# V pages of a paged cache issued from GpSimd's queue instead of SyncE's

## The edit

The V pages move from SyncE's list of instructions to GpSimd's, which reads each page number by itself and waits for `s_zvv` as before. SyncE keeps the K pages, in the same order, and reads the page number ahead of the wait for the buffer. GpSimd's loads of the first two gate rows, which stood ahead, now stand among the V pages, before the last sixteen.

```diff
@@ -703,35 +703,19 @@
             sp.wait_ge(s_wo, 1)
             sp.wait_ge(s_pg, 16)
 
-            def page_load(n, src, dst, landed):
+            def k_page(n):
                 i = page_index(n)
                 page = sp.value_load(pg[0:1, i:i + 1], min_val=0, max_val=sbk.shape[1] - 1)
-                sp.dma_start(dst, src[0, bass.ds(page, 1)].rearrange("o t h d -> (o t) (h d)")).then_inc(landed, 16)
-
-            def k_page(n):
                 if n >= KR:
                     sp.wait_ge(s_bkt, n - KR + 1)
-                page_load(n, sbk, kpg[:, n % KR, :], s_kp[n % KR])
-
-            def v_page(n):
-                if n >= VR:
-                    sp.wait_ge(s_zvv, n - VR + 1)
-                page_load(n, sbv, vpg[n % VR], s_vp[n % VR // 2])
-
-            for n in range(KR):
+                sp.dma_start(kpg[:, n % KR, :], sbk[0, bass.ds(page, 1)].rearrange("o t h d -> (o t) (h d)")
+                             ).then_inc(s_kp[n % KR], 16)
+
+            for n in range(8):
                 k_page(n)
-            for n in range(4):
-                v_page(n)
-                k_page(KR + n)
-            for n in range(4, 8):
-                v_page(n)
             sp.wait_ge(s_wo, 2)
             for n in range(8, NPG):
                 k_page(n)
-                if n >= 16:
-                    v_page(n - 8)
-            for n in range(NPG - 8, NPG):
-                v_page(n)
             sp.wait_ge(s_bkt, NPG)
             def branch_weights(i):
                 sp.dma_start(br[:, i, 0:512].rearrange("p (k n) -> p k n", k=2), cols(w_ba, i * SLOTW, SLOTW, 2)).then_inc(s_br[i], 16)
@@ -946,6 +930,7 @@
                 gp.wait_ge(s_spill[b], 16 * max(spill_count(k) for k in spilled if staged_no[k] % 2 == b))
                 gp.wait_ge(s_kout[b], rows_stored(row_units[-2 + b]))
             gp.wait_ge(s_ws, 2 * NW)
+            gp.wait_ge(s_pg, 16)
             gp.dma_start(qbT, qk_rows[0].rearrange("j p t -> p j t")).then_inc(s_qkl, 16)
             gp.dma_start(kbT, qk_rows[1].rearrange("j p t -> p j t")).then_inc(s_qkl, 16)
             gp.wait_ge(s_out, 16 * V_ROW_STORES)
@@ -953,13 +938,28 @@
             gp.wait_ge(s_wo, 2)
             gp.dma_start(vb[0:NEWK, TT - 1, :], s_sbv[0].rearrange("b j h d -> (b j) (h d)")).then_inc(s_vgl, 16)
             gp.wait_ge(s_woe, 2)
-            for i in range(KT):
-                if i >= 2:
-                    gp.wait_ge(s_ml, i - 1)
-                for j in range(2):
-                    gp.dma_start(sg[:, i % 2, j, :], gate_rows[j, i]).then_inc(s_gl[i % 2], 16)
-                if i == 2:
-                    gp.dma_start(gain, norm_cross[0:1, :].to_broadcast([P, D])).then_inc(s_vgl, 16)
+            def gate_rows_in(rows_now):
+                for i in rows_now:
+                    if i >= 2:
+                        gp.wait_ge(s_ml, i - 1)
+                    for j in range(2):
+                        gp.dma_start(sg[:, i % 2, j, :], gate_rows[j, i]).then_inc(s_gl[i % 2], 16)
+                    if i == 2:
+                        gp.dma_start(gain, norm_cross[0:1, :].to_broadcast([P, D])).then_inc(s_vgl, 16)
+
+            def v_page(n):
+                i = page_index(n)
+                page = gp.value_load(pg[0:1, i:i + 1], min_val=0, max_val=sbv.shape[1] - 1)
+                if n >= VR:
+                    gp.wait_ge(s_zvv, n - VR + 1)
+                gp.dma_start(vpg[n % VR], sbv[0, bass.ds(page, 1)].rearrange("o t h d -> (o t) (h d)")
+                             ).then_inc(s_vp[n % VR // 2], 16)
+
+            for n in range(NPG):
+                if n == NPG - VR:
+                    gate_rows_in(range(2))
+                v_page(n)
+            gate_rows_in(range(2, KT))
             gp.wait_ge(s_hn, row_at[("cross", TT - 1)] + 1)
             gp.dma_start(gain, norm_mlp[0:1, :].to_broadcast([P, D])).then_inc(s_vgl, 16)
             gp.wait_ge(s_hn, row_at[("mlp", TT - 2)] + 1)
```

## The program it belongs to

```python
k_past = cache_sb_k[layer][page_table].reshape(n_dec, past, SB_HEADS, HEAD_DIM)
v_past = cache_sb_v[layer][page_table].reshape(n_dec, past, SB_HEADS, HEAD_DIM)
...
# z = q.k / sqrt(d) + bias; beta = sigmoid(z)
log_1mb = jnp.where(causal, jax.nn.log_sigmoid(-z), 0.0)
suffix = lax.cumsum(log_1mb, axis=3, reverse=True) - log_1mb
a = jnp.where(causal, jnp.exp(jax.nn.log_sigmoid(z) + suffix), 0.0)
return jnp.einsum('bhqk,bkhd->bqhd', a.astype(v.dtype), v)
```

## Where the time went without the edit

| | |
|---|---|
| time, median of 3 runs | 2265.84 us (2265.22 to 2272.82) |
| the profiled execution: its time, its span | 2263.14 us, 2261.1 us |
| mean granted TensorE clock | 0.975 |
| TensorE busy, share of the span | 93% |
| VectorE, ScalarE, GpSimd busy | 40%, 27%, 5% |
| chain that ended last: TensorE, landings of DMA, of these `in_cache_sb_k` | 85%, 4%, 2% |
| K pages: loads, size, median from issue to landing | 128, 256 KB, 3.0 us |
| V pages: loads, size, median from issue to landing | 128, 256 KB, 3.0 us |
| gate rows loaded by GpSimd: loads, size, median to landing | 16, 544 KB, 4.7 us |

### One profiled run, no edit

One profiled execution on the slowest core, in us unless ns is written; L12 is line 12 of the kernel. 1 busy time (PEld: TensorE's weight loads), 2 busy tenths in 40 slices (PEclk: granted clock), 3 DMA queues, 4 the chain that ended last, 5 costly groups with the idle time before them and its releaser, 6 DMA issues.

```text
span 2261.1 us, 32891 instructions
## 1 busy us (share of the span) xinstructions
PE 2098.7 (93%) x13864; PEld 1785.1 (79%) x13864; DVE 915.3 (40%) x1148; ACT 599.6 (27%) x953; POOL 101.9 (5%) x180
## 2 busy tenths in 40 slices
PE   6999999999986689899999996799999999999998
PEld 6999999999964566566666763488889998889996
DVE  6121112111116837867652214624444334444336
ACT  5311111111150246555410223422111112111113
POOL 3120001001020000000010000000000000000000
PEclk9999999999998889999999997999999999999999
DMA  6777773212195357777633022011111111111102
GB/s 211 256 251 265 238 256 112 67 40 66 55 320 203 137 159 232 231 231 230 211 127 136 19 94 75 1 47 38 38 56 46 48 38 38 39 55 49 45 19 79
DMA packets 146132, 274.63 MB, mean 121 GB/s; under 512 B 10921, under 2 KB 83394, under 8 KB 145218
## 3 DMA queue, kind: packets, MB, share of 16 engines
q1 hardware_dynamic: 129874, 181.50, 25.5%
q10 hardware_dynamic: 2656, 46.80, 6.1%
q0 software_dynamic: 13456, 44.23, 5.8%
HBM read 244.72 MB, written 73.77 MB: 141 GB/s over the span
## 4 chain that ended last, share of the span: by engine, by line
PE 85%; DVE 5%; DMA 4%; issue 2%; SPq 2%; ACT 2%; PEldq 0%; ACTq 0%; PEld 0%; DVEq 0%
PE psum L1676 17%; PE psum L1009 13%; PE psum L1013 13%; PE psum L1011 13%; PE psum L990 5%; DMA RA<-in_cache_sb_k 2%; PE psum L1514 2%; PE psum L1432 1%; PE psum L1359 1%; PE psum L1360 1%; PE psum L1361 1%; PE psum L1542 1%; PE psum L1570 1%; PE psum L1466 1%; PE psum L1059 1%
## 5 line engine op out<-in xcount | busy, mean ns | idle before, releaser
L1009 PE MATMUL psum<-h0H,w0H 128*128 128x368 f32 (+1 forms) x1080 | 239.0, 330 | 1.7 <-DVE w0L L2296 1.7
L1013 PE MATMUL psum<-h0H,w0L 128*128 128x368 f32 (+1 forms) x1080 | 237.1, 328 | 0.0
L1011 PE MATMUL psum<-h0L,w0H 128*128 128x368 f32 (+1 forms) x1080 | 237.1, 328 | 0.0
L2599 DVE TENSOR_TENSOR xt<-psum,xt 128x1024 f32<-128x1024 f32 x144 | 176.2, 1224 | 138.7 <-PE psum L1676 138.7
L1009 PEld LDWEIGHTS psum<-h0H,w0H 128*128 128x128 f32 x1080 | 184.5, 188 | 2.0 <-DVE w0L L2296 2.0
L1011 PEld LDWEIGHTS psum<-h0L,w0H 128*128 128x128 f32 x1080 | 185.6, 188 | 0.0
L1013 PEld LDWEIGHTS psum<-h0H,w0L 128*128 128x128 f32 x1080 | 185.6, 188 | 0.0
L1676 PE MATMUL psum<-wH,hidH 128*128 128x512 f32 (+1 forms) x576 | 177.8, 390 | 0.0
L1676 PE MATMUL psum<-wH,hidL 128*128 128x512 f32 (+1 forms) x576 | 177.7, 390 | 0.0
L1676 PE MATMUL psum<-wL,hidH 128*128 128x512 f32 (+1 forms) x576 | 177.3, 389 | 0.0
L2296 DVE TENSOR_TENSOR w0L<-RA,w0H 128x1024 fp32r<-128x1024 f32 x46 | 56.4, 1225 | 278.9 <-ACT w0H L1727 278.8
(11 more groups left out here) (300 smaller groups left out, 2879.3 us busy)
## 6 DMA issues: line engine op xcount, KB each, us to landing
RA<-in_cache_sb_k SPq DMA_DIRECT2D x128, 256.0 KB, 3.0
RA<-in_cache_sb_v SPq DMA_DIRECT2D x128, 256.0 KB, 3.0
RA<-in_w_in SPq DMA_DIRECT2D x46, 512.0 KB, 6.1
PA<-in_w_up SPq DMA_DIRECT2D x16, 1024.0 KB, 5.3
PA<-in_w_down SPq DMA_DIRECT2D x16, 1024.0 KB, 4.9
out<-in_cache_win_k ACTq DMA_DIRECT2D x8, 2040.0 KB, 9.2
out<-in_cache_win_v ACTq DMA_DIRECT2D x8, 2040.0 KB, 15.0
RA<-in_cache_win_k SPq DMA_DIRECT2D x26, 512.0 KB, 6.8
```

The lines of the kernel that those rows point to most:

```text
L1009: pe.matmul(out, wh, rhs_high[:, k, a:b], start=(k == 0), stop=False)
L1011: pe.matmul(out, wh, rhs_low[:, k, a:b], start=False, stop=False)
L1013: last = pe.matmul(out, wl, rhs_high[:, k, a:b], start=False, stop=(k == len(high) - 1))
L2599: nc.vector.tensor_tensor(xt[0:n, t, :], psum[0:n, at:at + 1024], xt[0:n, t, :], ALU.add).then_inc(s_ev, 1)
```

## On the chip

Run time went down by 0.64%.

The changed kernel takes 2251.70 us (median of 8 runs, 2245.24 to 2255.88) beside 2265.89 us before (8 runs, 2262.20 to 2272.82): ratio 0.9936, 95% interval 0.9920 to 0.9952, 14.2 us less.

A forecast was written before the change was run, and what follows sets the result against it. SyncE's issuing of K and V pages, not the transfer, was taken to pace the stick-breaking stage; 14 of 17.7 us of K-page waits won, 2265.8 - 14 = 2252 us, range 2244 to 2264.

The forecast's parts named there:

- the terms of the sum: Time forecast: 2265.8 us before, less 14 us won of 17.7 us TensorE idleness ended by K pages, gives 2252.
- issue, not transfer, paces the stage: Stick-breaking stage: SyncE needs 17.8 us to issue a step's 16 pages, TensorE about 18.2; transfers run at 231 GB/s.
- SyncE alone with K at 8.9 us a step: SyncE's halved list in the stick-breaking stage: eight K pages at 1.11 us each need 8.9 us a step.
- GpSimd at an estimated 1.3 us a V page: GpSimd's V loads: 0.54 us a load plus 0.77 for the page number, 10.5 us a step, which fits.
- Its list was free: GpSimd in the stick-breaking stage was said to have nothing else to do.
- The gain, put at 14 us out of 17.7 us of waits for K: TensorE's stick-breaking stage: 14 us won, the remainder lost to more eviction waits and V pages sharing the engines.
- evictions: ScalarE's evictions ended 7.2 us of TensorE's idle time; expected to end a few more waits once K came early.
- the clock: TensorE's granted clock, 0.99 in the stage's steady part; the forecast sum has no term for it.
- the strongest way to slower: V bursts lengthen K landing beyond a ring of four: 1 us more in each of 16 steps, 2282 us; slower 0.10.
- the gate rows' leaving the start of the stage helps the first K pages: Start of the stick-breaking stage: four loads of gate rows leave it, helping the first K pages a little.
- nothing later takes the gain back: Stages behind stick-breaking: all wait for TensorE, so the gain, taken as 14 us, reaches the end.

## Looking back

### Why the prediction was right

The main cause: before, SyncE issued K and V pages in one list at 1.11 us each, about half of it reading the page number, so K pages came 2.22 us apart, eight of them in 17.8 us, and TensorE, which needs 16.8 us for such a step (268.95 us of busy time after, in 16 steps), waited for them. With V taken off the list K pages can come 1.11 us apart, and the stage shortens from 305.7 to 291.1 us. That it is the issuing, and neither the second queue nor the transfers, is shown by three runs: with one queue and one reading per page for K and V together the kernel took 2251.75 us, as fast as the changed one with 2251.70; with the changed kernel's K pages slowed to 2.19 us by two useless readings it took 2270.84 us, no faster than the kernel before; with the rest of the change and V still on SyncE it took 2270.75 us, slowed in part by gate rows that load beside the pages. The kernel before took 2267.34 us beside these three.

- Time: 2252 us was forecast, 2251.70 measured. That it came within 0.3 us is partly luck, since the terms of the sum were off, as told below.
- That issue, not transfer, paces the stage: right. The rate was 229 GB/s before and 242 after in the main part of the stage, and the kernel with one queue and one reading per page moved the pages at 240 GB/s. The comparison given for it was loose, though: 17.8 us of issuing was set against the 18.2 us that a step took, waits included, and by these two the list fits. TensorE's own busy time is the one to set beside it: 17.1 us a step before (273.45 in 16), 16.8 after.
- SyncE alone with K at 8.9 us a step: right, 1.11 us a page, and it then waits 153 us for TensorE to free buffers, where it waited 33 before, 26 of either at the stage's start. The Trainium skill, "DMA: Bandwidth & Descriptors", section "Issuing engines are not separate DMA queues", says that a second issuing engine saves only the sequencer's time to start a transfer, usually small beside the transfer. The first half is what the kernel with one reading for K and V shows, which gained as much with one issuing engine; here that time was not small, 1.11 us against 3.0 us to landing with two or three pages in flight.
- GpSimd at an estimated 1.3 us a V page: 1.16 measured, 9.3 us for eight, and no wait of TensorE for a V page shows in the stage. Its list was free, as said.
- The gain, put at 14 us out of 17.7 us of waits for K: the total is right, its terms were mis-sized. The waits for K fell by 10.1 us, from 17.7 to 7.6, not by 14; evictions ended 0.6 us more (7.2 to 7.8). A term was missing, the clock, which the forecast put at nothing: TensorE's busy time in the stage fell by 4.5 us (273.45 to 268.95) at a higher granted clock. Idleness of all kinds down 10.1 (32.2 to 22.1) and busy time down 4.5 make the 14.6 us by which the stage shortened.
- Why 7.6 us of waits stayed: K pages land later, 4.6 us after issue against 3.0, beside V pages that are issued eight in a row. So the strongest way to slower that was named, bursts of V that a ring of four K buffers doesn't hide, did act, but small: what it left is less than half of the waits before. That the bursts cause this is argued from two kernels whose K pages come nearly equally far apart: with V in bursts on GpSimd and one useless reading on SyncE (1.64 us between K pages) K landed after 4.6 us and 11.0 us of waits stayed; with each V page right behind its K page on SyncE (1.59 us) K landed after 3.7 us and 4.9 us stayed. The two differ in the queue as well, and their times, 2254.80 and 2251.75 us, aren't apart beyond the noise.
- That the gate rows' leaving the start of the stage helps the first K pages: moved with V still on SyncE (and with the earlier reading) they shortened the part of the stage until the first V page is used from 40.8 to 39.4 us, but the kernel was not faster. In the changed kernel that part took 37.9 us, and 38.8 us with the gate rows left at the start and one reading per page. How much the gate rows gave isn't shown.
- That nothing later takes the gain back: right; the branch stage starts as soon as the last V products are done, and the parts behind it kept their length to 1.9 us of 1147.

### What to carry to other kernels

A queue whose loads follow each other at one fixed interval, with the issuing engine hardly ever waiting, may be paced by its instructions and not by its bytes; the interval times the loads in a step, set against the consumer's busy time in that step, tells it before anything is built. It gives the size of the gain only roughly: 17.8 us against 17.1 us of busy time before, in 16 steps, makes about 11 us here, near the 10.1 us by which the idleness fell; the other 4.5 us came from the busy time. Where addresses come from registers, the readings are part of that interval: one reading shared by two loads was here worth as much as a second issuing engine. Compare the busy time beside the idle time: here a third of the gain was in it.

### What the runs showed of the hardware that was not expected

**On SyncE a reading of a page number costs more than starting the load.** One more reading adds 0.53 to 0.55 us to SyncE's interval, and leaving one out shortened a pair of pages by 0.63 us; the load itself takes 0.34 us there and 0.54 us on GpSimd. About half of a reading is the register load, the rest the checks of the value and what lies between. Source view of L708, kernel before (line, queue, operation, number, least, median and greatest ns, first and last start):

```profile
L708 SPq TENSOR_LOAD <-pg x256: 262/269/473, 784.2 to 1103.9; - x128
```

The Trainium skill, "DMA: Bandwidth & Descriptors", section "Latency and other measured facts", gives about 600 ns as the floor of such a load. The trace doesn't agree: the load took 0.27 us, and a whole reading with its checks stays under 600 ns.

**TensorE's busy time rose where it waited more.** It was 273.5, 274.5 and 275.4 us in the stage for the three kernels that wait 17.7 to 24.0 us for K pages (before, rest of the change alone, two more readings; granted clock from the first V page on 0.99, 0.97 and 0.98), and 268.7 to 269.0 us for the other three, all at 1.00. One dip of the kernel before shows how: the granted clock was 1.00 from 1035.0 to 1041.5 us, TensorE then waited 1.81 us for a K page until 1043.3 us, and behind the wait the clock was 0.67 for 5.1 us, in part of it thus at the lower level, 1.2 GHz. Matmuls (start us, us, engine, line, operation, idle before), and then two windows, kernel before:

```profile
1043.29 0.66 PE L1514 MATMUL psum<-ident,RA 128*128 128x128 f32 x4 [1.81 <-DMA RA<-in_cache_sb_k]
1043.88 1.39 PE L1466 MATMUL psum<-RQ 64*128 64x384 f32 x4
1045.20 0.39 PE L1471 MATMUL psum<-maskb,identb 128*128 128x128 bf16 x2
1045.53 2.93 PE L1542 MATMUL psum<-RQ,qbb 128*32 128x512 f32 x16
...
1063.25 1.92 PE L1542 MATMUL psum<-RQ,qbb 128*32 128x512 f32 x16
```

```profile
1043.30:1048.40 5.10, 5.10 (x27) 1.45 (x27) 0.00 (x0) 1.64 (x3) 0.00 (x0) 0.67 0.83 240
1060.00:1070.00 10.00, 9.70 (x140) 6.20 (x139) 8.50 (x16) 5.72 (x9) 0.00 (x0) 1.00 0.78 239
```

The sixteen score matmuls (L1542) took 2.93 us behind that wait and 1.92 us in the next step. Not every gap does this: from 980 to 990 us TensorE was busy only 7.17 of 10 us and the clock stayed at 1.00. That the waits bring the dips on is read from these rows; no run tested it by itself.
